# The indexer's key columns as a tile of their own, split into high and low parts

## What was changed

The 64 key columns leave the 16 indexer tiles and form one tile `("ki", 0)` of 128 partitions by 16 x 64 columns, placed after the last indexer tile and before key head 10. ScalarE and GpSimd split it in four quarters of 256 columns, in turn between heads 9 and 10, in the same `w_hi` and `w_lo`. TensorE makes four products for each of the 16 chunks (high by high, high by low, low by low, low by high), accumulated in 64 rows of bank 4. The sums of even and odd chunks are no longer apart, so the product with `ifold` that added them is gone. The four quarters count in `hi_ready`, `lo_ready` and `part_used` like those of a head.

```diff
-IW = B4 * IB + IDIM
+IW = B4 * IB
...
+INDEX_KEYS = NH
+SPLIT = [*range(10), INDEX_KEYS, *range(10, NH)]
+TURN = {h: n for n, h in enumerate(SPLIT)}
...
     TILES += [("idx", k) for k in IDX_AFTER.get(h, ())]
+    if h == 9:
+        TILES.append(("ki", 0))
...
+    def split_tile(h):
+        return ("ki", 0) if h == INDEX_KEYS else ("k", h)
+    def split_width(h):
+        return KC * IDIM // PARTS if h == INDEX_KEYS else PW
...
-                    if before[0] == "k":
-                        sp.wait_ge(lo_ready, PARTS * (before[1] + 1))
+                    if before[0] in ("k", "ki"):
+                        turn = TURN[INDEX_KEYS if before[0] == "ki" else before[1]]
+                        sp.wait_ge(lo_ready, PARTS * (turn + 1))
...
-            for h in range(NH):
+            for h in SPLIT:
...
                 for u in range(PARTS):
-                    pool.wait_ge(hi_ready, PARTS * h + u + 1)
-                    w = ring[:, RING_POS["k", h] % RING, PW * u:PW * (u + 1)]
-                    nc.gpsimd.tensor_tensor(WL[:, u, :], w, WH[:, u, :].bitcast(F32), ALU.subtract).then_inc(lo_ready, 1)
+                    pool.wait_ge(hi_ready, PARTS * TURN[h] + u + 1)
+                    n = split_width(h)
+                    w = ring[:, RING_POS[split_tile(h)] % RING, n * u:n * (u + 1)]
+                    nc.gpsimd.tensor_tensor(WL[:, u, 0:n], w, WH[:, u, 0:n].bitcast(F32), ALU.subtract).then_inc(lo_ready, 1)
...
                 nc.scalar.activation(QISB, ps[3][:, 0:IBW], ACT.Copy).then_inc(idx_evac, 1)
-                nc.scalar.activation(KISB, ps[4][:, 0:T], ACT.Copy).then_inc(idx_evac, 1)
+                act.wait_ge(part_used, PARTS * (TURN[INDEX_KEYS] + 1))
+                nc.scalar.activation(KISB[0:IDIM, :], ps[4][0:IDIM, 0:T], ACT.Copy).then_inc(idx_evac, 1)
...
             softmax_exp(1)
+            high_parts(INDEX_KEYS)
             high_parts(10)
             indexer_evac()
...
-                r = slice(IDIM * (k % 2), IDIM * (k % 2 + 1))
-                for part in (XH, XL):
-                    ins = mm(ps[4][r, 0:T], w[:, B4 * IB:IW], part[:, k, :].bitcast(F32), start=k < 2 and part is XH,
-                             stop=k >= KC - 2 and part is XL)
                 ins.then_inc(tile_used, 1)
+
+            def indexer_keys():
+                dst, first = ps[4][0:IDIM, 0:T], PARTS * TURN[INDEX_KEYS]
+                for u in range(PARTS):
+                    chunks = [(4 * u + i, slice(IDIM * i, IDIM * (i + 1))) for i in range(4)]
+                    pe.wait_ge(hi_ready, first + u + 1)
+                    for k, c in chunks:
+                        mm(dst, WH[:, u, c], XH[:, k, :], start=k == 0, stop=False)
+                        mm(dst, WH[:, u, c], XL[:, k, :], start=False, stop=False)
+                    pe.wait_ge(lo_ready, first + u + 1)
+                    for k, c in chunks:
+                        mm(dst, WL[:, u, c], XL[:, k, :], start=False, stop=False)
+                        ins = mm(dst, WL[:, u, c], XH[:, k, :], start=False, stop=k == KC - 1)
+                    ins.then_inc(part_used, 1)
...
                     for k in IDX_AFTER[h]:
                         indexer(k)
+                    indexer_keys()
                     pe.wait_ge(q_roped, 1)
                     probs_transpose(0, 2)
...
-                    mm(ps[4][0:IDIM, 0:T], IFOLD, KISB, start=True, stop=True)
-                    mm(ps[4][0:IDIM, T:2 * T], IPERM, KISB, start=True, stop=True).then_inc(ki_perm, 1)
+                    mm(ps[4][0:IDIM, T:2 * T], IPERM[0:IDIM, :], KISB[0:IDIM, :], start=True, stop=True).then_inc(ki_perm, 1)
```

More of the change, by code:

```diff
@@ L96 @@
 _at = 0
-for _name, _w in (("ident", P), ("sum4", P), ("fold", Q), ("perm", P), ("iperm", IDIM), ("ifold", IDIM), ("freq", 1), ("ifreq", 1),
+for _name, _w in (("ident", P), ("sum4", P), ("fold", Q), ("perm", P), ("iperm", IDIM), ("freq", 1), ("ifreq", 1),
                   ("rank", PK), ("ones", 1), ("mhalf", 1)):
@@ L104, in used @@
 def used(tile):
-    return sum(kind != "k" for kind, _ in TILES[:POS[tile] + 1])
+    return sum(kind not in ("k", "ki") for kind, _ in TILES[:POS[tile] + 1])
 def layer_kernel(nc, d, out):
@@ L157, in layer_kernel @@
     IDENT, ONES, SUM4, FOLD = (const(n) for n in ("ident", "ones", "sum4", "fold"))
-    PERM, IPERM, IFOLD, RANK = (const(n) for n in ("perm", "iperm", "ifold", "rank"))
+    PERM, IPERM, RANK = (const(n) for n in ("perm", "iperm", "rank"))
     MHALF = const("mhalf")
@@ L313, in _ @@
                     ("k", 13): (("subk", SUBK[:, :, :]), ("ple", PLET[:, :, :]))}
-            width = {"idx": IW}
+            width = {"idx": IW, "ki": KC * IDIM}
             for kind, k in TILES:
@@ L323, in _ @@
                 if (kind, k) == ("v", 11):
-                    sp.wait_ge(part_used, PARTS * NH)
+                    sp.wait_ge(part_used, PARTS * len(SPLIT))
                 if (kind, k) == ("gate", GATE_EARLY):
@@ L403, in high_parts @@
             def high_parts(h):
-                n = RING_POS["k", h]
+                n, wide = RING_POS[split_tile(h)], split_width(h)
                 act.wait_ge(tile_loaded[n % RING], 16 * (n // RING + 1))
                 for u in range(PARTS):
-                    if h:
-                        act.wait_ge(part_used, PARTS * (h - 1) + u + 1)
-                    nc.scalar.activation(WH[:, u, :], ring[:, n % RING, PW * u:PW * (u + 1)], ACT.Copy).then_inc(hi_ready, 1)
+                    if TURN[h]:
+                        act.wait_ge(part_used, PARTS * (TURN[h] - 1) + u + 1)
+                    nc.scalar.activation(WH[:, u, 0:wide], ring[:, n % RING, wide * u:wide * (u + 1)], ACT.Copy).then_inc(hi_ready, 1)
             act.wait_ge(loaded["xq"], 16)
@@ L432, in key_squares @@
             def key_squares(h):
-                act.wait_ge(part_used, PARTS * (h + 1))
+                act.wait_ge(part_used, PARTS * (TURN[h] + 1))
                 if h == 0:
@@ L662, in indexer_keys_rope @@
                 dve.wait_ge(idx_evac, 2)
-                seq(nc.vector.tensor_tensor(KIT[lo, :], ps[4][lo, 0:T], COS[lo, tab], ALU.mult))
+                seq(nc.vector.tensor_tensor(KIT[lo, :], KISB[lo, :], COS[lo, tab], ALU.mult))
                 nc.vector.tensor_tensor(KIT[lo, :], KIT[lo, :], ITMP[lo, 0:T], ALU.add).then_inc(ki_roped, 1)
@@ L901, in indexer @@
                 for b in range(B4):
-                    mm(blocks(3, b, IB), OWNT[:, chunk(k), :], w[:, IB * b:IB * (b + 1)], start=k == 0, stop=k == KC - 1)
-                r = slice(IDIM * (k % 2), IDIM * (k % 2 + 1))
-                for part in (XH, XL):
-                    ins = mm(ps[4][r, 0:T], w[:, B4 * IB:IW], part[:, k, :].bitcast(F32), start=k < 2 and part is XH,
-                             stop=k >= KC - 2 and part is XL)
-                ins.then_inc(tile_used, 1)
+                    ins = mm(blocks(3, b, IB), OWNT[:, chunk(k), :], w[:, IB * b:IB * (b + 1)], start=k == 0, stop=k == KC - 1)
+                ins.then_inc(tile_used, 1)
+            def indexer_keys():
[11 more added lines that the diff above has]
+                    ins.then_inc(part_used, 1)
             def key_head(h):
@@ L918, in key_head @@
                     chunks = [(4 * u + i, slice(P * i, P * (i + 1))) for i in range(4)]
-                    pe.wait_ge(hi_ready, PARTS * h + u + 1)
+                    pe.wait_ge(hi_ready, PARTS * TURN[h] + u + 1)
                     for k, c in chunks:
@@ L922, in key_head @@
                         mm(dst, WH[:, u, c], XL[:, k, :], start=False, stop=False)
-                    pe.wait_ge(lo_ready, PARTS * h + u + 1)
+                    pe.wait_ge(lo_ready, PARTS * TURN[h] + u + 1)
                     for k, c in chunks:
@@ L1193, in constants @@
     c[:, CONST_COLS["iperm"]] = np.tile(rotate(IDIM, IROT)[:IDIM], (P // IDIM, 1))
-    c[:, CONST_COLS["ifold"]] = p % IDIM == m[:, :IDIM]
     for name, rot in (("freq", ROT), ("ifreq", IROT)):
@@ L1228, in chunks @@
         return c(a.reshape(-1, P, a.shape[1]).transpose(1, 0, 2))
-    idx = np.concatenate([np.concatenate([qi.reshape(D, B4, IBW), wi.reshape(D, B4, IH // B4)], axis=2).reshape(D, -1), ki], axis=1)
+    idx = np.concatenate([qi.reshape(D, B4, IBW), wi.reshape(D, B4, IH // B4)], axis=2)
     gple = norm_ple.reshape(B4, 4, P).transpose(2, 1, 0).reshape(P, KC)
@@ L1240 @@
         "w_idx": c(idx.reshape(KC, P, IW)),
+        "w_ki": c(ki.reshape(KC, P, IDIM).transpose(1, 0, 2).reshape(1, P, KC * IDIM)),
         "w_q": c(np.concatenate([qa, qb], axis=1).reshape(KC, P, D)),
```

## The computation

```python
hn = rms_norm(h, norm_mix[i])
proj = hn @ w_in[i]
qa, ka, va, qb, kb, vb, qi, ki, wi = jnp.split(proj, offs, axis=-1)
...
qi = partial_rope(qi.reshape(B, S, IDX_HEADS, IDX_DIM), positions)     # 16 heads x 64
ki = partial_rope(ki[:, :, None, :], positions)[:, :, 0, :]            # 64 columns
...
logits = einsum('bqhi,bsi->bqhs', qi, ki) * IDX_DIM ** -0.5
score = einsum('bqh,bqhs->bqs', wi * IDX_HEADS ** -0.5, relu(logits))  # then top 64 keys of each query
...
h = h + concatenate([out_a, out_b], axis=-1) @ w_out[i]
h = h + peer_ffn(rms_norm(h, norm_ffn[i]), ...)   # picks 16 experts of 16384 per head, gathers their rows
h = h + sigmoid(rms_norm(h, norm_ple[i]) @ ple_gate[i]) * (p[i] @ ple_proj[i])
```

## Baseline

| | |
|---|---|
| timed runs, median (lowest to highest) | 584.33 us (583.73 to 585.55) |
| profiled execution, span of the slowest core (all cores) | 586.9 us (565.2 to 586.9) |
| PE busy | 361.0 us, 61% |
| PE weight loads busy | 209.2 us, 36% |
| DVE busy | 174.5 us, 30% |
| ACT busy | 85.1 us, 15% |
| POOL busy | 223.1 us, 38% |
| transferred | 182.86 MB, mean 312 GB/s |
| chain that ended last | DMA 45%, PE 28%, issue 9%, DVE 7%, POOL 6% |

### Profiler output for the unedited kernel

The page is one execution under the profiler, slowest core; times in us unless marked ns, Lnnn a source line. Parts: engine busy times, 40 slices in busy tenths (PEclk is TensorE's granted clock), DMA queues, the critical chain, the costliest instruction groups (busy, mean ns, idle before and its releaser), DMA issues.

```text
span 586.9 us, 7330 instructions; the slowest of 8 cores (565.2 to 586.9 us)
## 1 busy us (share of the span) xinstructions
PE 361.0 (61%) x2648; PEld 209.2 (36%) x2648; DVE 174.5 (30%) x302; ACT 85.1 (15%) x182; POOL 223.1 (38%) x177
## 2 busy tenths in 40 slices
PE   2799998999999989766661000000006665876754
PEld 2787777647898948621111000000001111121200
DVE  1900701031333641000006766767671000000001
ACT  2623142224223312000100000000001000000001
POOL 0775566306034710000000226485757554745000
PEclk9899899999999998897655555555556898989876
DMA  8999999979989999999999999999998999999595
GB/s 232 334 345 342 342 339 308 330 234 310 349 265 336 350 302 334 342 307 323 342 340 343 344 337 314 326 315 314 320 302 281 327 331 295 263 327 319 171 308 220
DMA packets 31813, 182.86 MB, mean 312 GB/s; under 512 B 3809, under 2 KB 4225, under 8 KB 14881
## 3 DMA queue, kind: packets, MB, share of 16 engines
q1 hardware_dynamic: 17666, 114.97, 58.8%
q0 software_dynamic: 13824, 67.12, 35.3%
q10 hardware_dynamic: 288, 0.31, 0.3%
HBM read 182.12 MB, written 0.26 MB: 311 GB/s over the span
## 4 chain that ended last, share of the span: by engine, by line
DMA 45%; PE 28%; issue 9%; DVE 7%; POOL 6%; SPq 2%; ACT 1%; DVEq 0%; POOLq 0%; ACTq 0%
DMA ring<-in_w_k 12%; DMA later<-in_v,expert_index 10%; DMA later<-in_u,expert_index 10%; DMA ring<-in_w_query 7%; PE bank L982 5%; POOL later L348 5%; DMA ring<-in_w_proj 4%; PE bank L872 3%; PE bank L1004 3%; DVE later L831 3%; PE bank L906 3%; PE bank L921 2%; PE bank L925 2%; PE bank L922 2%; PE bank L1160 2%
## 5 line engine op out<-in xcount | busy, mean ns | idle before, releaser
L1160 PE MATMUL bank<-later,work 128*32 128x512 f32 x256 | 72.9, 668 | 163.9 <-DVE work L836 133.9
L370 POOL TENSOR_TENSOR w_lo<-ring,w_hi 128x512 fp32r<-128x512 f32 x64 | 84.4, 1342 | 84.0 <-ACT w_hi L410 82.7
L348 POOL DMA_INDIRECT later<-in_u,expert_index x32 | 57.9, 1808 | 108.2 <-DVE expert_index L819 60.4
L1160 PEld LDWEIGHTS bank<-later,work 128*32 128x32 f32 x256 | 14.0, 117 | 220.5 <-issue 220.3
L348 POOL DMA_INDIRECT later<-in_v,expert_index x64 | 65.8, 1028 | 47.3 <-PE bank L1160 25.9
L831 DVE SCALAR_TENSOR_TENSOR later<-later,work 128x2048 f32<-128x2048 f32 x32 | 73.4, 2293 | 30.7 <-DMA later<-in_u,expert_index 30.7
L872 PE MATMUL bank<-ring,own_t 128*32 128x512 f32 x448 | 72.3, 698 | 14.2 <-DMA ring<-in_w_query 12.5
L921 PE MATMUL bank<-x_hi,w_hi 128*128 128x256 f32 x256 | 67.3, 294 | 5.3 <-ACT w_hi L410 5.3
L922 PE MATMUL bank<-x_lo,w_hi 128*128 128x256 f32 x256 | 65.5, 287 | 0.0
L921 PEld LDWEIGHTS bank<-x_hi,w_hi 128*128 128x128 f32 x256 | 50.4, 197 | 7.9 <-issue 7.7
L922 PEld LDWEIGHTS bank<-x_lo,w_hi 128*128 128x128 f32 x256 | 50.3, 196 | 0.1
(11 more groups left out here) (196 smaller groups left out, 329.6 us busy)
## 6 DMA issues: line engine op xcount, KB each, us to landing
ring<-in_w_k SPq DMA_DIRECT2D x16, 1024.0 KB, 18.5
ring<-in_w_q SPq DMA_DIRECT2D x16, 1024.0 KB, 22.9
ring<-in_w_query SPq DMA_DIRECT2D x16, 1024.0 KB, 18.1
ring<-in_w_out SPq DMA_DIRECT2D x15, 1024.0 KB, 17.8
ring<-in_w_v SPq DMA_DIRECT2D x10, 1024.0 KB, 15.7
ring<-in_w_gate SPq DMA_DIRECT2D x9, 1024.0 KB, 26.0
ring<-in_w_idx SPq DMA_DIRECT2D x16, 552.0 KB, 10.7
later<-in_w_v SPq DMA_DIRECT2D x5, 1024.0 KB, 13.9
```

Of the source, the lines that this page charges most:

```text
L348: nc.gpsimd.indirect_dma_start(dst, None, table, bass.IndirectOffsetOnAxis(ap=IDX[:, which, pick:pick + 1], axis=0)).then_inc(done, 16)
L370: nc.gpsimd.tensor_tensor(WL[:, u, :], w, WH[:, u, :].bitcast(F32), ALU.subtract).then_inc(lo_ready, 1)
L1160: ins = mm(blocks(PEERBANK[s], 2 * s + j), DG[:, g, :], HALVES[:, slot, BW * j:BW * (j + 1)], start=g == 0, stop=g == PICKS - 1)
```

## A guess before measuring

The prediction took most of the span as transfer-bound, but TensorE as late at the indexer tiles, pausing the DMA engines. Recovering about 5.5 of 6.7 us of pauses gave 584.3 - 5.5 = 578.8 us, range 576.0 to 583.0 us.

## Measured

New time over old: 0.9949, so faster.

| | before | changed |
|---|---|---|
| timed runs, median (lowest to highest) | 585.34 us (582.98 to 587.76) | 581.46 us (579.91 to 603.55) |
| profiled execution: its time, span of the slowest core | 586.9 us span, core 0 | 581.42 us, span 579.8, core 2 |
| PE busy, instructions | 361.0 us, 2648 | 354.0 us, 2646 |

The ratio of the changed kernel to the one before is 0.9949, with a 95% interval of 0.9928 to 0.9969: faster, by 585.34 x 0.0051 = 3.0 us (1.8 to 4.2). The direction is as forecast, the size is about half of the 5.5 us.

The account below looks back on a forecast made before the run.

Parts of the forecast that it names:

- the 5.5 us: Whole kernel: ring slots come free 5 to 6 us sooner, so about 5.5 of 6.7 us of DMA pauses is recovered.
- The 64 new products: New key-column tile on TensorE: 64 one-pass products at 0.12 us each take 7.7 us.
- Key head 9: Before the new tile: ends near 113.6 instead of 118.4 us, about 4.8 us early, held by its landing and split.
- The splits: New tile on ScalarE and GpSimd: its splits into high and low parts fit into idle time of both.
- The pauses of the transfers: DMA at 0.65 busy over 12 us and 0.59 over 6 us: pauses hold 4.2 + 2.5 = 6.7 us.
- the old products: Indexer tiles on TensorE: four-pass products on the key columns take 1.01 us per tile, 16.2 us over 16 tiles.
- The product with `ifold`: Small fold product on TensorE: its removal saves about 0.5 us.
- The step that failed: Start of key head 10 on TensorE, after the new tile: claimed to come 5 to 6 us earlier.
- the waiting: TensorE ahead of head 10: one or two microseconds for the last indexer tile and the new one to land.
- 17.04 us for a query tile: Later in the kernel: TensorE waits for transfers again, 17.04 us for a query tile.
- The strongest counter-case: New tile lands late, in series before head 10: 7.7 us added, partly absorbed, about 587 us; chance of slower 0.07.

## Review

### Why the gain was real and half of what was forecast

**The main cause of the outcome.** TensorE got its plain float32 products on the key columns off its path and came earlier to the first weighted inputs: at 142.2 instead of 145.4 us on the mean core. Ring slots came free earlier, the DMA pause at 118 to 130 us fell from 4.1 to 0.3 us, and 3.0 us (1.8 to 4.2) reached the end. That TensorE's time there carries to the end was tested: with half of the products on the key columns simply left out the weighted inputs started at 139.0 us and the kernel took 0.9876 of the time before; on another chip, with small spare products besides that put the ends of TensorE's program blocks (256 instructions each) back where they were, they started at 141.3 us and it took 0.9928 (0.9884 to 0.9972). The lead is the cause of a gain in both, 4.1 us of lead for about 4 us of time in the second; its exact share of the larger gain is not shown.

**What was right.** The 64 new products cost 7.3 us at the full clock (forecast 7.7). Key head 9 was to end 4.8 us earlier, held by the landing of its tile and the split of it; on the mean core it ended at 113.8 instead of 118.3 us, 4.5 us earlier. The splits did fit into idle time of ScalarE and GpSimd. The pauses of the transfers were the place to look.

**What was mis-sized without harm.** The prediction took the old products at the 1.01 us per tile that they have in the chain, 16.2 us in all. With them gone the products on the own tokens got shorter too. A tile took 1.58 us before (first three rows, core 0) and takes 0.44 us where none waits (last row, seven tiles of the changed kernel on core 2), so 1.14 us a tile or 18.2 us went:

```profile
102.71 1.01 PE bank L906 x4
103.72 0.58 PE bank L902 x8
104.30 1.01 PE bank L906 x4
115.44 3.25 PE L919 MATMUL bank<-ring,own_t 128*32 128x260 f32 x56
```

The product with `ifold` was priced at 0.5 us; from the start of head 10 to the weighted inputs 0.3 us went. TensorE had 18.2 + 0.3 - 7.3 = 11.2 us less work, not some 9.

**The step that failed.** The prediction let head 10 start 5 to 6 us earlier, allowing one or two microseconds of waiting for the last indexer tile and the new tile to land. Head 10 started at 133.8 instead of 136.7 us on the mean core, 2.9 us earlier, and the weighted inputs 3.2 us. From the end of head 9 to the start of head 10 the kernel before took 18.3 us; the prediction had this shrink by 0.4 to 1.4 us (10.1 less 7.7 less the waiting), and it grew to 19.9. So the term that was mis-sized is the waiting. On the mean core TensorE idled 1.0 us between 100 and 107 us (before 0.1), 0.6 between 107 and 118 and 3.6 between 118 and 130 (before none), for head 9's tile, the last indexer tiles and the new tile; the last two stretches, 4.2 us, stand against the one or two. A second term was left out: the lower clock behind the waits. From the first to the last of the new products 8.7 us passed on the mean core, and 7.5 us on every core of the kernel in which TensorE does not wait ahead of them (the new tile between indexer tiles 9 and 10). Idle time and clock make 6.3 of the 8.0 us between the work saved and the lead. The rest is not accounted for; part of it may lie in the same waits, as the profile draws eight products as 0.65 us that follow each other every 0.44, and so shows each wait some 0.2 us short.

On core 1 of the changed kernel TensorE waits before its first new product, and the next ones take 0.21 us each instead of 0.11:

```profile
121.98 0.65 PE L919 MATMUL bank<-ring,own_t 128*32 128x260 f32 x8 [0.78 <-DMA ring<-in_w_idx]
123.93 0.44 PE L929 MATMUL bank<-x_hi,w_hi 128*64 128x256 f32 x1 [1.31 <-ACT w_hi L425]
124.17 0.41 PE L930 MATMUL bank<-x_lo,w_hi 128*64 128x256 f32 x1
...
127.25 0.28 PE L929 MATMUL bank<-x_hi,w_hi 128*64 128x256 f32 x1
127.37 0.28 PE L930 MATMUL bank<-x_lo,w_hi 128*64 128x256 f32 x1
```

The granted clock of the same core by stretch (the third number from the end) shows the drop to the lower level of 1.2 GHz after the idle time, and the return:

```profile
123.90:127.20 3.30, 3.27 (x16) 3.30 (x17) 0.00 (x0) 0.81 (x3) 2.79 (x4) 0.52 1.01 318
127.20:131.00 3.80, 3.80 (x35) 3.80 (x34) 0.00 (x0) 1.26 (x2) 2.18 (x2) 1.00 1.02 334
```

Six of the eight cores show such products. The root is the order: the tile lands last, and 7.3 us of work stands behind that landing, where an indexer tile has 0.44 us. With the same tile moved between indexer tiles 9 and 10, and its split ahead of the softmax on ScalarE, the weighted inputs started at 138.6 us, a lead of 6.8 us. That is more than the 5 to 6 us that the prediction had counted on, and it shows that the place of the tile, not the price of its products, kept the lead small.

**The pauses did not vanish, they moved.** The prediction held that 5.5 of the 6.7 us of pauses in two stretches (118 to 130 and 160 to 166 us, core 0) would be recovered. In these two stretches they were: on the mean core the pauses fell from 6.5 to 1.4 us. But with a lead of only 3.2 us the transfers ran ahead of TensorE again: pauses rose from 2.9 to 3.9 us between 130 and 172 us and from 2.0 to 3.2 us between 172 and 262 us. The sum from 118 to 262 us fell by 1.6 us. The router (the stage that picks the experts) started 2.2 us earlier, so the pauses do not account for all of that. Nor did TensorE wait 17.04 us for a query tile, as the prediction read the chain: that is the transfer's stretch, and the wait of TensorE before that tile was 1.63 us.

**The strongest counter-case** was that the late tile would cost more than it saves, about 587 us. Its mechanism was real (a tile in series that lands late); it took away 3.6 us of lead, not all of it.

**What a repair of the order alone brings.** With the tile between, the kernel took 0.9936 of the time before (0.9912 to 0.9959), no measurable gain over the 0.9949 of the changed kernel. TensorE waits for its own program where a block of 256 instructions ends; here it met such a block end after 104 of the 128 small products of the first values and waited 2.3 to 4.2 us on six cores for the next block. With the block ends moved by spare products the same kernel took 0.9891 (0.9815 to 0.9966), an interval too wide to tell it from 0.9936. In the last values the kernel before and the changed one meet two block ends each, at almost the same products (2648 and 2646 product records in all), so this does not explain the difference between them. It fits that kernels with 64 to 120 instructions less gained more than their lead. The stretch from the second weighted inputs to the end of the values took 30.1 us in the changed kernel and 26.4 with only the block ends moved.

**What stays open.** How much of those 3.7 us reaches the end, and how much of a lead beyond 3.2 us. The changed kernel with its block ends moved took 0.9925 (0.9897 to 0.9952) of the time before, not apart from 0.9949; the kernel before with them moved took 1.0002, but its first key head also began some 7 us late. On lead, with a block end at about the same product of the last values, the weighted inputs at 139.0 us went with 0.9876 (0.9847 to 0.9906) and at 142.8 us with 0.9925 (0.9897 to 0.9952), which speaks for it; the moved tile, with 3.6 us more lead and 0.9936, does not.

### What to carry to other kernels

When work is bundled into one tile, ask when that tile lands and how much work stands behind the landing: some 11 us less TensorE work became 3.2 us of lead, and 6.8 us with the tile a few places earlier. A wait also has a second price, the lower clock on the products behind it. Before a deleted instruction is credited with a gain, compare the waits put down to "issue" in bursts of small products: an experiment that leaves work out moves the block ends of the program, and needs a twin with spare instructions that puts them back.

### What the runs showed of the hardware

- TensorE waits for its own program in bursts of short instructions while the transfer queues are full. The queue q8 moves 22 packets of 16 KB in the whole execution, and TensorE's 5292 product and load records are nearly 21 times 256. In the changed kernel (core 2) the wait from 235.19 to 238.40 us has a packet of this queue between 236 and 237 us, where the data queue keeps the DMA engines busy:

```profile
q1 hardware_dynamic: 38, 0.31, 109.7%
q8 instruction: 1, 0.02, 5.5%
```

- The same block end can cost nothing or 4 us. In the first values the changed kernel passes all 128 products without a wait, the kernel with the tile between, 3.6 us earlier on the mean core, waits 2.3 to 4.2 us after the 104th. Why its block came later was not tried. An estimate from the rows of the changed kernel on core 2, counting back 256 instructions: the block that ended at 235.19 us was entered near 227.7 us and lasted 7.5 us, and the next one was there 10.7 us after that entry; the one behind it lasted 5.4 us and its successor was there after 7.8. The block that ended in the first values without a wait had lasted some 8.6 us. So the waits stand where a block is used up faster than the next arrives.
- After idle times of 0.8 and 1.3 us with eight short products between them (core 1) the granted clock was 0.52 for 3.3 us. The same pattern on core 2 (0.83 and 1.93 us) left it at 1.00, so a trace of one core does not tell this cost.
- Chips differ: on one the kernel before took 592.14 us, on another 584.69 and 585.77. Between 100 and 118 us the transfers of the kernel before with spare products ran at 325 GB/s on the mean core of the slower chip; without them, not on that chip, they ran at 331.
